# The expert sums of the first fourteen units on TensorE, moved by three ticks of the work beside them

### What does this kernel compute?

```python
def peer(h, w_query, query_gain, sub_keys_1, sub_keys_2, expert_down, expert_up):
    ...
        top_s, pos = lax.top_k(cand_s, PEER_TOPK)
        experts = jnp.take_along_axis(cand_i, pos, axis=-1)
        gates = jax.nn.softmax(top_s, axis=-1)
        u = expert_down[experts]
        vv = expert_up[experts]
        act = jax.nn.gelu(jnp.einsum("thkd,td->thk", u, hb, preferred_element_type=jnp.float32),
                          approximate=False)
        return jnp.einsum("thk,thkd->td", (gates * act).astype(vv.dtype), vv)
```

### Which lines change?

Only TensorE's program changes, and only for the first 14 units. Ahead of a quad's sum the late chain is made up to one tick short of `beat(u + 1, 4 * g)`, the tick that goes with the dot of the next unit, where it was made up to two ticks past it; unit 0 keeps its old tick. The late work that is emitted behind a unit ends three ticks earlier too, for all 14. No instruction is added or removed.

```diff
-                    other.upto(beat(u + 1, 4 * g) + 2 if u < WIDE else beat(u, 4 * g))
+                    other.upto(beat(u + 1, 4 * g) - 1 if 0 < u < WIDE else beat(u + (u == 0), 4 * g) + 2 * (u == 0))
...
                 if u < WIDE:
-                    other.upto(beat(u + 2, 0) + 1)
+                    other.upto(beat(u + 2, 0) - 2)
```

### What does the profiler show before the change?

One profiled execution on the slowest core, in us unless ns is written; L12 is line 12 of the kernel. 1 busy time (PEld: TensorE's weight loads), 2 busy tenths in 40 slices (PEclk: granted clock), 3 DMA queues, 4 the chain that ended last, 5 costly groups with the idle time before them and its releaser, 6 DMA issues. The chain is left out here.

```text
span 2807.4 us, 28658 instructions
## 1 busy us (share of the span) xinstructions
PE 2072.2 (74%) x9278; PEld 1197.5 (43%) x9278; DVE 1747.3 (62%) x3835; ACT 918.5 (33%) x2562; POOL 882.3 (31%) x783
## 2 busy tenths in 40 slices
PE   7999799999999999888987757759653533333333
PEld 4544444445588578777653435436330200000000
DVE  3259834347734332544677989885748778777865
ACT  2021402235610233132545644544632322222220
POOL 0000000013300000000556657777854344444442
PEclk9999899999999999989998767879875765555556
DMA  6422023223455452014899989999999999999997
GB/s 270 165 90 86 35 77 142 72 83 98 147 221 214 165 195 90 31 38 160 286 395 382 326 315 356 361 410 412 373 410 421 420 421 421 421 415 414 412 409 318
DMA packets 157268, 735.35 MB, mean 262 GB/s; under 512 B 17552, under 2 KB 49824, under 8 KB 107968
## 3 DMA queue, kind: packets, MB, share of 16 engines
q0 software_dynamic: 105984, 536.92, 48.2%
q1 hardware_dynamic: 50992, 196.44, 18.7%
q10 hardware_dynamic: 144, 0.17, 0.0%
HBM read 726.05 MB, written 7.42 MB: 261 GB/s over the span
## 5 line engine op out<-in xcount | busy, mean ns | idle before, releaser
L3911 PE MATMUL bank<-ring,xT 128*32 128x512 f32 x1408 | 383.3, 893 | 327.4 <-DVE xT L3747 249.7
L3724 DVE CUSTOM_DVE_ANT_0 ring<-ring,second_arena 128x1024 f32<-128x1024 f32 x280 | 343.4, 1227 | 122.0 <-DMA ring<-in_peer_experts,experts_stacked 76.2
L3911 PE MATMUL bank<-second_arena,xT 128*32 128x512 f32 x640 | 248.7, 966 | 206.7 <-DVE xT L3747 206.2
L554 PE MATMUL bank<-hT,ring 128*128 128x512 f32 (+1 forms) x1040 | 370.8, 518 | 2.3 <-PEq L4050 1.3
L3724 DVE CUSTOM_DVE_ANT_0 second_arena<-second_arena 128x1024 f32<-128x1024 f32 x232 | 284.8, 1228 | 103.9 <-DMA second_arena<-in_peer_experts,experts_stacked 55.1
L3911 PEld LDWEIGHTS bank<-ring,xT 128*32 128x32 f32 x1408 | 69.3, 141 | 502.2 <-issue 501.5
L554 PEld LDWEIGHTS bank<-hT,ring 128*128 128x128 f32 x1040 | 196.6, 190 | 179.3 <-issue 169.2
L3639 POOL DMA_INDIRECT second_arena<-in_peer_expert_down,experts x100 | 113.6, 1136 | 452.3 <-DVE experts L3698 404.9
L3639 POOL DMA_INDIRECT ring<-in_peer_expert_up,experts_stacked x196 | 230.6, 1177 | 74.1 <-issue 55.8
L3639 POOL DMA_INDIRECT ring<-in_peer_experts,experts_stacked x156 | 171.8, 1101 | 227.0 <-PE bank L3911 182.9
L552 PE MATMUL bank<-ring,hT 128*128 128x512 f32 (+1 forms) x512 | 217.2, 583 | 10.9 <-DMA ring<-in_weights 6.6
(11 more groups left out here) (579 smaller groups left out, 3681.6 us busy)
## 6 DMA issues: line engine op xcount, KB each, us to landing
ring<-in_weights SPq DMA_DIRECT2D x66, 2048.0 KB, 8.4
ring<-in_weights SPq DMA_DIRECT2D x14, 1024.0 KB, 8.1
second_arena<-in_weights SPq DMA_DIRECT2D x12, 1024.0 KB, 8.3
decay<-acum_scratch SPq DMA_DIRECT2D x16, 512.0 KB, 5.5
ring<-in_peer_expert_up,experts_stacked POOLq DMA_INDIRECT x196, 7.1
decay<-acum_scratch SPq DMA_DIRECT2D x24, 128.0 KB, 3.9
ring<-in_peer_experts,experts_stacked POOLq DMA_INDIRECT x156, 14.8
second_arena<-in_peer_experts,experts_stacked POOLq DMA_INDIRECT x132, 14.7
```

The costliest lines, as they stand in the source:

```text
L554: last = pe.matmul(held[i][0:wide, 0:self.width], w[:, kk, i * P:i * P + wide], fixed[:, which * ring.depth + kk, :], **flags)
L3724: post(dve, dve.tensor_tensor_reduce(row, row, tokens, 1.0, 0.0, ALU.mult, ALU.add, dots[:, u % 2, at:at + 1]), dotted)
L3911: last = pe.matmul(sums[i][half][blocks(q), :], diag[(u * RK + 4 * g + q) % DR], rows[q][:, half * 512:(half + 1) * 512], start=(h == 0 an ...
```

### How long did it take before?

| what | value |
| --- | --- |
| median of 3 runs | 2810.57 us (2809.84 to 2815.11) |
| profiled execution: its own time | 2809.29 us |
| profiled execution: span | 2807.4 us |
| PE, DVE, ACT, POOL busy | 74%, 62%, 33%, 31% of the span |
| software queue (the gathers) | 536.92 MB |
| granted TensorE clock, mean | 0.834 |

### What was predicted before the run?

The prediction took the gathers on the DMA engines to bound the kernel, with time to win only from 1550 to 1760 us. 2810.6 - 6 gave 2804.5 us, expected between 2791 and 2818 us.

### Faster or slower?

Run time went up by 0.84%.

The changed kernel takes 2832.18 us (median of 10 runs, 2824.69 to 2842.14) against 2810.04 us (10 runs, 2803.24 to 2815.11), some 22 us slower. The quotient of the medians is 1.0079; the ratio estimated from all runs is 1.0084, with a 95% interval of 1.007 to 1.0099. The profiled execution took 2828.77 us, its span is 2826.9 us and its mean granted clock 0.839.

A forecast was written before the change was run, and what follows sets the result against it.

The forecast's parts named there:

- What ends the program: From about 1760 us the gathers keep the DMA engines busy all the time, at 421 GB/s from 2110 us.
- The room: Between 1550 and 1760 us, DMA shares of 0.90, 0.82 and 0.96 leave 22.4 us of idle DMA to win.
- a sum whose rows and diagonal are there comes about 7 us sooner: On TensorE, three ticks at an estimated 2.4 us each, more than GpSimd's longest wait for a sum, 6.4 us.
- turns into waits for the dots, which don't move: On GpSimd, 11.4 us of waits for sums nearly vanish; part becomes waits for VectorE's dots, whose times stay put.
- The gain: The sums' share of 22.4 us idle DMA, a third or 7.5 us, of which 6 us was counted.
- earlier sums bring nothing where DMA is full: Later in the program TensorE, already waiting 58.4 us for up rows, waits longer, but the rows' landing sets the pace.
- The rival that the prediction named: TensorE stands at unlanded rows, holding late chain, dots and slots up to 7 us a time; it ends at 2830 us.

### Why was the prediction wrong?

The main cause: the earlier sum makes TensorE stand at up rows that have not landed, and the late work behind it, the rest of the layer that is woven into the same program, is held. With that wait alone moved three ticks (numbered cuts of the late work) earlier, and the matmuls left where they were, the kernel took 2847.06 us, 36.6 us more than before. With the wait for the diagonals alone moved it took 2814.54 us, a ratio of 1.0005 with an interval of 0.9989 to 1.002. Moving the matmuls along with the wait for the rows, as the change does, gives 14.9 us of the 36.6 back.

What ends the program was read rightly: the gathers set the end, and a lag of 19.7 us at the first dot of unit 16 is still 19.5 us in the spans. The room was put at 1550 to 1760 us, where the DMA engines are not full (the stretch from 1340 to 1410 us, at a share of 0.89 before, was left out; it read 0.87 after). The change lost time just there: the DMA share of the three stretches of 70 us went from 0.90, 0.82 and 0.96 to 0.72, 0.91 and 0.89, so idle DMA rose from 22.4 to 0.48 x 70 = 33.6 us, 11 us more. By the rates the loss there is larger: 84 GB/s less, summed over the three stretches, are 5.9 MB, an estimate of 14 us at 421 GB/s. From 1760 to 2110 us another 59 GB/s less, summed over five stretches, are 4.1 MB or 10 us.

The step that the prediction put as "a sum whose rows and diagonal are there comes about 7 us sooner" held its own condition and did not look whether it was met. A sum adds up four gathered up rows (a quad), and in the quad that was followed through the traces, the first of unit 3 (of 32 units, each one head of 128 tokens), it came just as they landed: before the change the sum started 6.3 us after its last gather was issued and waited 0.44 us. After the change it was 6.7 us, with 5.58 us of standing. The sum moved 4.0 us instead of 7. Not every quad was so close: the next one started 12.4 us after its last gather, without a wait. But from 1550 to 1760 us TensorE's waits for up rows in the ring went from 2 of 4.7 us in all to 8 of 26.1 us. The small wait of before did not show rows long in hand: late work covered the landing. (The 7 us was itself a little small: before, units 3 to 5 take 160 us for 60 ticks, so three ticks are 8 us.)

The step that failed worst was that a part of GpSimd's waits for sums "turns into waits for the dots, which don't move". GpSimd's waits for sums did vanish, 11.4 to 0.6 us from 1550 to 1760 us, as forecast. But the dots moved: VectorE's late work waited for the late matmuls behind the held sum, and the dot is emitted behind that late work. GpSimd's waits for dots went from 21.9 to 46.5 us, 24.6 us more against 10.8 us won; the longest, 9.80 us, leads back through one dot and two late steps of VectorE to TensorE's 5.58 us and the late matmuls behind it. That an engine's program is in order is what carries the wait over to work that has no need of the rows. The Trainium skill, page "Perfetto Trace Analysis", section "Sequencer Loop", has an engine's instructions read one after the other and wait for their semaphores; the trace agrees, with 5.58 us of idle TensorE ahead of late matmuls that stand behind the sum in the program.

The gain was counted at 6 us, and the cost stood in no term of the sum. What an earlier sum is worth where its rows are already there stays open: the 14.9 us are measured against the kernel with the early wait, in which the sums themselves were held back (GpSimd waited 54.8 us for them from 1340 to 1760 us, 40.0 us before the change and 16.0 us after it).

That earlier sums bring nothing where DMA is full was nearly right: with the sums of units 6 to 13 alone early the kernel took 2816.91 us, 6.4 us more, though TensorE stood 74.3 us for up rows from 1760 to 2110 us against 58.4. With units 1 to 5 alone it took 2831.48 us, 21.0 us more, all of it behind by the first dot of unit 6. The stretch, and not the number of early sums, sets the price. That it is dear because the late chain has no slack there, and not only because the DMA engines are not full, was argued and is not shown.

The rival that the prediction named, TensorE standing at rows not yet landed with the late chain, the dots and the slots late behind it, was the mechanism that came. Slower by over 0.2% was given a chance of 0.23. That its 2830 us lies close to the measured 2832 is luck: it was counted from 15 waits between 1760 and 2110 us, a fifth of 7 us each, and the loss came mostly from earlier sums, where TensorE's waits for rows had been small.

Open is how the loss divides between standing still and the pace afterwards. After the 5.58 us of idle the granted clock from 1546 to 1558 us read 0.50, the lower of its two levels (1.2 GHz), and the sum and late matmuls up to VectorE's waits took longer than the same work before: the sum 3.64 us against 1.92, 14 late matmuls of L2381 3.25 against 1.77. The Trainium skill, page "TensorE: Matmul & The Clock Gate", section "What's actually happening", has the clock set by how busy the engine has lately been; the trace agrees, 0.50 behind an idle stretch. The kernel before had such stretches too: behind 6.96 us of idle its clock from 1520 to 1530 us read 0.50. Over the whole program TensorE's busy time hardly changed, 2072.2 to 2073.8 us, and the mean granted clock was 0.834 and 0.839, so the clock was not lower on the whole; what it cost on the path that counted no run here shows, since none held the clock up through a wait.

### What carries over to other kernels?

Before an instruction is moved forward in an engine's program, measure when its operands land, not how long it waits now: a short wait can mean that the work ahead of it just covers the landing. On an engine that also serves another chain, an early wait for data holds that chain too, and through it the engines that work with it in turn; here GpSimd's waits for sums fell by 10.8 us and its waits for dots grew by 24.6 us. Price the move stretch by stretch: here the early sums of 5 units cost 21.0 us and those of 8 others 6.4 us.

### What was unexpected of the hardware?

The length of the same matmuls behind a wait: 14 matmuls of late work (L2381) took 1.77 us where TensorE had been kept busy and 3.25 us behind 5.58 us of idle and the sum, with a granted clock of 1.00 from 1543 to 1549 us in the kernel before and of 0.50 from 1546 to 1558 us in the changed one. Here the work that a wait of a few microseconds had delayed also ran slower, on the path to the dot that GpSimd waited 9.80 us for.
